# Last down-projection: VectorE makes the low parts of all weight slices, GpSimd none

**Trace summary.** The page is one execution under the profiler, slowest core; times in us unless marked ns, Lnnn a source line. Parts: engine busy times, 40 slices in busy tenths (PEclk is TensorE's granted clock), DMA queues, the critical chain, the costliest instruction groups (busy, mean ns, idle before and its releaser), DMA issues.

```text
span 1137.5 us, 15721 instructions; the slowest of 8 cores (1128.4 to 1137.5 us)
## 1 busy us (share of the span) xinstructions
PE 1089.3 (96%) x6252; PEld 956.7 (84%) x6252; DVE 756.6 (67%) x943; ACT 476.6 (42%) x702; POOL 333.6 (29%) x347
## 2 busy tenths in 40 slices
PE   5997999999999999998999999989997999999997
PEld 5987788888888888886788888888887999999995
DVE  3698788989888888875766869773445101423357
ACT  3863444444444444443543456551115211124365
POOL 1459236455456356211000004010014000301244
PEclk8899999999999999998999999999998999999999
DMA  9731265554554645459858866743329316978881
GB/s 259 225 126 37 84 153 120 148 120 133 141 131 136 155 120 149 107 156 250 241 165 240 249 216 208 217 168 111 130 92 316 115 71 217 346 248 282 296 307 46
DMA packets 71330, 200.02 MB, mean 176 GB/s; under 512 B 8344, under 2 KB 9752, under 8 KB 71256
## 3 DMA queue, kind: packets, MB, share of 16 engines
q1 hardware_dynamic: 51448, 140.50, 39.0%
q0 software_dynamic: 19808, 58.50, 19.1%
HBM read 162.01 MB, written 42.73 MB: 180 GB/s over the span
## 4 chain that ended last, share of the span: by engine, by line
PE 81%; DVE 8%; DMA 6%; ACT 2%; POOL 1%; issue 1%; SPq 1%; DVEq 0%; ACTq 0%
PE ps L956 21%; PE ps L958 21%; PE ps L957 21%; PE ps L1220 15%; DMA w_corner<-in_weights 2%; DMA h_f<-h_scratch 2%; DVE ring_lo L1780 1%; PE ps L1262 1%; PE ps L1015 1%; PE ps L992 1%; DMA x_edge<-in_x 1%; DMA pool_scale_b<-in_pool_scale 1%; DVE a_lo L1806 1%; DVE y_st L1789 1%; DVE y_st L1794 1%
## 5 line engine op out<-in xcount | busy, mean ns | idle before, releaser
L956 PE MATMUL ps<-a_hi,w_hi 128*128 128x512 f32 (+1 forms) x416 | 150.3, 361 | 5.0 <-DVE w_lo L1751 5.0
L957 PE MATMUL ps<-a_lo,w_hi 128*128 128x512 f32 (+1 forms) x416 | 148.9, 358 | 0.0
L958 PE MATMUL ps<-a_hi,w_lo 128*128 128x512 f32 (+1 forms) x416 | 148.7, 358 | 0.0
L956 PE MATMUL ps<-ring_hi 128*128 128x512 f32 x308 | 122.0, 396 | 7.4 <-DVE ring_lo L1778 7.2
L958 PE MATMUL ps<-ring_hi,ring_lo 128*128 128x512 f32 x308 | 120.9, 392 | 0.0
L957 PE MATMUL ps<-ring_lo,ring_hi 128*128 128x512 f32 x308 | 120.9, 392 | 0.0
L1877 DVE SCALAR_TENSOR_TENSOR conv<-u_t,cols,conv 128x1023 f32<-128x1023 f32 x80 | 103.4, 1293 | 19.1 <-ACT conv L1499 17.5
L956 PE MATMUL ps<-t_hi,sum_hi 128*128 128x512 f32 x240 | 93.4, 389 | 0.0
L957 PE MATMUL ps<-t_lo,sum_hi 128*128 128x512 f32 x240 | 93.4, 389 | 0.0
L958 PE MATMUL ps<-t_hi,sum_lo 128*128 128x512 f32 x240 | 93.4, 389 | 0.0
L956 PEld LDWEIGHTS ps<-a_hi,w_hi 128*128 128x128 f32 x416 | 78.9, 190 | 16.8 <-issue 5.2
(11 more groups left out here) (299 smaller groups left out, 2584.3 us busy)
## 6 DMA issues: line engine op xcount, KB each, us to landing
w_raw<-in_weights SPq DMA_DIRECT2D x94, 512.0 KB, 5.0
raw_more<-in_weights SPq DMA_DIRECT2D x48, 512.0 KB, 7.0
sum_scratch<-conv POOLq DMA_DIRECT2D x66, 256.0 KB, 4.8
w_own<-in_weights SPq DMA_DIRECT2D x32, 512.0 KB, 5.5
w_raw<-sum_scratch SPq DMA_DIRECT2D x44, 256.0 KB, 3.2
w_raw<-in_weights SPq DMA_DIRECT2D x44, 256.0 KB, 4.4
w_raw<-g_scratch SPq DMA_DIRECT2D x33, 256.0 KB, 3.9
g_scratch<-conv POOLq DMA_DIRECT2D x11, 512.0 KB, 5.9
```

The source lines that it names most:

```text
L956: mm(dst, lhs[0], rhs[0], start=start, stop=False, skip_group_check=more)
L957: mm(dst, lhs[0], rhs[1], start=False, stop=False, skip_group_check=more)
L958: return mm(dst, lhs[1], rhs[0], start=False, stop=stop, skip_group_check=more)
```

**Old kernel.**

| | us |
|---|---|
| runs of the kernel before, lowest, median, highest | 1141.15, 1142.63, 1143.8 |
| profiled execution, device time | 1139.32 |
| its span on core 2, the slowest in the trace | 1137.5 |
| spans of the eight cores | 1128.4 to 1137.5 |
| TensorE busy over the span | 1089.3 (96%) |
| VectorE, ScalarE, GpSimd busy | 756.6, 476.6, 333.6 |

**Computes.**

```python
def conv_glu(h, w_up, conv_w, conv_b, w_down):
    u = h @ w_up                      # 1024 -> 2 * 2816
    # causal depthwise convolution of width 3 on u, then
    gate, val = jnp.split(c, 2, axis=-1)
    return (jax.nn.silu(gate) * val) @ w_down      # 2816 -> 1024

x = x + rms_norm(f, gains[3])         # f: the result of conv_glu
```

**Patch.**

`gpsimd_splits` returns False for every slice. GpSimd's seven subtractions (line 896) are gone, and VectorE makes the low parts of all 22 slices (line 1751), in program order, at the same steps. TensorE waits for `split_dve` alone. Nothing else differs: ScalarE's program, the slices' places, the loads and the matmuls are the same.

```diff
 def gpsimd_splits(s):
 
-    return s >= DOWN1 and (s - DOWN1) % 3 == 2
+    return False
```

**Forecast.** The prediction saw TensorE as the bound, stalled in the down stage by GpSimd's late low parts. Removing 2.79 us there, 0 elsewhere, gave 1142.63 - 2.79 = 1139.8 us, range 1137.4 to 1142.6.

**After the run.** The kernel needs nearly the same time, 0.27% less.

The changed kernel took 1139.64 us (median of 22 runs), the kernel before 1142.70 beside it. The ratio of the two is 0.9973, with a 95% interval of 0.9964 to 0.9982: 3.1 us less, between 2.1 and 4.1. The forecast was 1139.8 us and 2.79 us less.

A forecast was written before the change was run, and what follows sets the result against it.

The forecast's parts named there:

- The sum: Down stage: TensorE's stalls, read from start to start, go away; -2.79 us there, 0 elsewhere.
- Added instructions: Seven more VectorE subtractions of 128x1024, taken at 1.21 us each, within TensorE's 1.40 us a slice.
- ScalarE's order: Down stage: g_hi without wait, high parts of slices 8 and 11 at 1105.5 and 1110.7; tightest slack 0.5 us at 11.
- Slice 2 and the tail: Slice 2's low part hides in the up stage (0.2 us without cover); the tail moves as a whole.
- the split into two mechanisms: Down stage: GpSimd is late through steady contention with VectorE and, separately, through the order ahead of slice 8 (1.19 us hole).
- second mechanism: GpSimd's slice 5 delays g_f, ScalarE waits 1.40 us before g_hi, so slice 8 is late: hole of 1.19 us.
- The steady mechanism: Down stage: GpSimd and VectorE block each other, so GpSimd's low part takes 3.24 us instead of about 2.4.
- The prediction's 4.57 us: ScalarE copy, GpSimd subtraction at 3.24 us and handoffs, from TensorE's end of slice k - 4; 4.05 us available.
- A stall at slice 8 or 11: Rival: something unseen holds ScalarE or GpSimd's g_f, stalling up to 1.19 us; time 1141.0, chance 0.08.
- VectorE as the bound: Rival: VectorE low parts average 1.75 us in the down stage, +2.9 us on the time; 1145.5, chance 0.04.
- The clock: Rival: filled holes lower TensorE's clock to 0.91, +3.0 us in the down stage; 1142.8, chance 0.03.

The follow-up runs named there:

- the second comparison: The changed kernel itself, measured once more against the kernel before on the same chip: ratio 0.9975, -2.8 us, stage 30.1 us.
- The kernel with three places: The changed kernel with three places for split slices instead of four: ratio 0.9988 to the kernel before, -1.4 us, stage 32.0 us.
- the spare subtractions: The changed kernel plus GpSimd subtracting 128x1024 in an unread place at slices 5, 8, 11, 14, 17, 20: ratio 1.0032 to the kernel before, +3.7 us.
- the kernel with 1.47: The changed kernel plus a spare 128x256 VectorE subtraction before each low part from slice 4: ratio 0.9992 to the kernel before, -0.9 us, stage 32.1 us.

**Why the prediction was right, and where it was not.**

**The sum.** The loss read from starts, 2.79 us, was the gain: the stage went from 33.45 to 30.52 us (2.93). The 0.14 more is the pitch in a run of matmuls, taken as 0.2335 from the first eight slices; after the change it is (1135.79 - 1105.59) / 130 = 0.2323. The time fell by 3.1 (2.1 to 4.1), and by 2.8 in the second comparison.

**Added instructions.** 1.21 us each was right (1.20 back to back, 1.22 as a median), because the long ones did belong to the collision: GpSimd by itself takes 2.38, and a reader beside VectorE costs it 1.6 each time. The low parts beside g_f and g_lo rise to 1.5 us only.

**ScalarE's order.** g_hi without a wait, the high parts of slices 8 and 11 at the forecast tenth of a microsecond, no stall at slice 11. The kernel with three places shows the table load's price where the slack is gone: 0.93 us. No instruction of ScalarE in the stage waits for a load.

**Slice 2 and the tail.** Slice 2 costs nothing, as the kernel that leaves it on GpSimd shows. From the last matmul's start to the end of the span it is 5.9 us in both profiles.

**What failed: the split into two mechanisms.** The prediction treated the hole ahead of slice 8 as one with a cause of its own, and said that slices 2 and 5 "bring nothing themselves", although its own second mechanism begins with GpSimd's slice 5. Slice 5 alone does remove the hole ahead of slice 8, and in its place 2.2 us of holes stand ahead of slices 11 and 13, as much as those ahead of 8, 11, 14, 17 and 20 had been together (2.1). So the holes are not independent, and taking one away sets the order in which the two engines meet later.

The steady mechanism holds for the late holes, but its 3.24 us is no length of its own. GpSimd's slice 11 and VectorE's slice 12 in the kernel before (with slice 13, the pair of the earlier trace rows):

```profile
1112.29 2.66 POOL L896 TENSOR_TENSOR w_lo_down<-w_own,w_hi_down 128x1024 fp32r<-128x1024 f32 x1 [1.82 <-ACT w_hi_down L1409]
```

```profile
1113.37 2.67 DVE L1751 TENSOR_TENSOR w_lo_down<-raw_more,w_hi_down 128x1024 fp32r<-128x1024 f32 x1 [0.68 <-ACT w_hi_down L1409]
```

GpSimd ends slice 11 at 1114.95, VectorE slice 12 at 1116.04 and slice 13 at 1117.17, and GpSimd slice 14 at 1119.45: one ends 1.1, 1.1 and 2.3 us after the other, 4.5 us a round of three slices, against TensorE's 4.20. The kernel before took 4.49 (slices 14 and 17 start at 1119.60 and 1124.09). The prediction's 4.57 us is the same loop, read from TensorE's end of slice 10 (1115.04) to its start of slice 14 (1119.60); it exceeds the 4.05 by about two holes of 0.24, not one, as one stands ahead of slice 11 and one ahead of slice 14.

With every sixth slice on GpSimd the sum is 7.9 us (5 x 1.13 + 2.28) against 8.40, and the holes are gone. With the lengths that the engines have by themselves it would be 5 x 1.20 + 2.34 = 8.3, and the round of the kernel before 4.7, more than it took. The kernels with slice 5 or 8 moved want less in total and were no faster. And the spare subtractions, shorter at 2.0 us where they wait least, cost VectorE 1.6 us each and not 2.3. So the sum of what both want fits the late holes, but that it and nothing else sets the pace is not shown.

None of this touched the forecast, since the change takes all of GpSimd's part away; a forecast of the stage with slice 5 or 8 moved, by taking away the hole ahead of slice 8 alone (31.8 us), would have been wrong by 1.2 and 1.7 us.

**The rivals.** A stall at slice 8 or 11: absent. VectorE as the bound: it decides above 1.40 us a slice, as the kernel with 1.47 shows by its 2.0 us, but the change stays at 1.20. The clock: granted 1.00 throughout the filled stage. The warning on the peak-current limiter in the Trainium skill ("TensorE: Matmul & The Clock Gate") would have had the clock fall in the filled stage, and the trace of the changed kernel doesn't agree: 1.00 for 30.80 us.

**What to carry to other kernels.**

Read the loss of an engine from the distances between its starts: here the table of waits named 1.2 us and the starts 2.8. When two engines share work and both read SBUF, add up what both want per round and compare it with the consumer's round, before looking at any single wait; here the sum was a good first test, though not a shown rule. Moving only the slice that a wait names can give nothing. Try a split with the sum under the round and read the starts again, since the order in which the engines meet changes with it.

**What was not expected of the hardware.**

Six GpSimd subtractions that nobody waits for make the changed kernel's stage 6.4 us longer (36.5 us against 30.1), more than twice what the change brought. A VectorE instruction can be put back by a GpSimd instruction that starts before it by only 0.16 us: 3.43 us for work of 1.2. A write of 128x1024 by GpSimd costs VectorE nothing. And the one stage in which the granted clock fell to its lower level is not a filled one but the emptiest of all, that with GpSimd alone, on one core of eight.
